# Meta-token projections of w_in: a padded stationary tile in float32 instead of split moving columns

## The edit

The meta columns are zero-padded from 16 to 32 per 128-row tile and kept in float32 (`um`), and they become the stationary operand. The split weights, read as float32, move: 256 columns (two chunks) at a time, first whi, then wlo. The eight 128-row tiles go to four groups of 32 output partitions of one bank, two tiles to each, so 16 products make a part. ScalarE copies the part out, and a product with `msel`, a 128x16 matrix of four stacked identities, sums the four groups and, where wanted, turns the result. Chunks 1 and 5 are no longer marked in `chunk_done` on their own: their mark comes with that of chunk 2 or 6. The turning of the meta values in `turn_keys` is gone, and `state_parts` takes the meta block last.

```diff
@@ -64,7 +64,8 @@
-WITH_META = ["gk", "lr", "gv", "sk", "sv"]
+META_AFTER = {0: (0, 1), 2: (1, 2), 6: (5, 2), 13: (12, 2), 15: (14, 2)}
+DONE_LATER = [1, 5]
 IN2 = ([("q", P * j) for j in range(8)] + [("k", D + P * j) for j in range(7)] + [("v", 2 * D + P * j) for j in range(8)]
@@ -152,8 +153,8 @@
         xlo = sb("xlo", [P, KT, T], F32R)
-        mhi = sb("mhi", [P, KT, META], F32R)
-        mlo = sb("mlo", [P, KT, META], F32R)
+        MW = 32
+        msel = sb("msel", [P, META])
         hidhi = sb("hidhi", [P, 2, T], F32R)
@@ -174,7 +175,7 @@
         small = sb("small", [P, 256])
-        um = sb("um", [P, KT, META])
+        um = sb("um", [P, KT, MW])
@@ -322,15 +323,14 @@
         mk = msc[:, 0:32].rearrange("p (j t) -> p j t", j=2)
-        mvT = msc[:, 32:96].rearrange("p (j t) -> p j t", j=4)
         skm = msc[:, 96:112]
-        svmT = msc[:, 112:128]
         skmrot = msc[:, 128:144]
...
         vm = tl(21)[0:META, :]
+        mp_lr, mp_gk, mp_s, mp_gv = tl(9)[:, 0:RANK], tl(7)[:, 0:256], tl(7)[:, 256:512], tl(8)
         svm = tl(24)[0:META, 272:400]
@@ -581,8 +581,6 @@
                     hi(1 + kt // 2)
-            act.wait_ge(s("um_ready"), 1)
-            A_(mhi[:, :, :], um[:, :, :], ACT.Copy).then_inc(s("start_copied"), 1)
@@ -641,9 +639,25 @@
                     A_(kdT[:, 2 * q:2 * q + 2, :], bank[4 + q][:, :].rearrange("p (c k) -> p c k", c=2), ACT.Copy)
-                A_(kdmT, bank[6][0:META, 0:256], ACT.Copy)
-                A_(svm, bank[6][0:META, 256:384], ACT.Copy)
-                A_(vm, bank[7][0:META, :], ACT.Copy).then_inc(s("kt_out"), 1)
+                A_(kdmT, bank[6][0:META, 0:256], ACT.Copy).then_inc(s("kt_out"), 1)
+
+            def meta_part(dst, c0):
+
+                A_(dst, bank[3][:, c0:c0 + dst.shape[1]], ACT.Copy).then_inc(s("meta_out"), 1)
+
+            def meta_sum(n):
+
+                act.wait_ge(s("meta_sum"), n)
+                if n == 1:
+                    ins = A_(lrT[:, 0:META], bank[3][0:RANK, 272:288], ACT.Copy)
+                elif n == 2:
+                    ins = A_(mk, bank[3][:, 0:2 * META].rearrange("p (j t) -> p j t", j=2), ACT.Copy)
+                elif n == 3:
+                    A_(svm, bank[3][0:META, 256:384], ACT.Copy)
+                    ins = A_(skm, bank[3][:, 384:384 + META], ACT.Copy)
+                else:
+                    ins = A_(vm, bank[3][0:META, :], ACT.Copy)
+                ins.then_inc(s("meta_out"), 1)
@@ -654,7 +668,6 @@
-            nmeta = 0
             for c, (name, c0) in enumerate(IN1):
@@ -663,6 +676,9 @@
                     continue
+                if c == 1:
+                    meta_sum(1)
+                    soft_gate()
                 if c == 5:
@@ -671,22 +687,13 @@
                     take_turned()
+                    meta_sum(4)
                 if c == 18:
...
                 j = sum(1 for x in IN1[:c] if x[0] == name)
-                if name == "gv":
-                    for jj in (j - 1, j):
-                        A_(mvT[:, jj, :], bank[3][:, nmeta * META:(nmeta + 1) * META], ACT.Copy)
-                        nmeta += 1
-                elif name in WITH_META:
-                    pm = bank[3][:, nmeta * META:(nmeta + 1) * META]
-                    nmeta += 1
-                    dst = {"gk": lambda: mk[:, j, :], "lr": lambda: lrT[:, 0:META],
-                           "sk": lambda: skm, "sv": lambda: svmT}[name]()
-                    A_(dst, pm[0:RANK] if name == "lr" else pm, ACT.Copy)
                 if name == "gk":
@@ -708,11 +715,14 @@
                 ins.then_inc(s("in1_out"), 1)
+                if c in META_AFTER:
+                    meta_part(*{0: (mp_lr, 256), 2: (mp_gk, 0), 6: (mp_s, 256), 13: (mp_gv[:, 0:256], 0),
+                                15: (mp_gv[:, 256:512], 256)}[c])
+                if c in (3, 7):
+                    meta_sum(c // 3 + 1)
                 if c == SV_TURN:
...
                     A_(sv, bank[(sl + 1) % 3][:, :].rearrange("p (b v) -> p b v", b=NB), ACT.Copy).then_inc(s("in1_out"), 1)
-                if c == 1:
-                    soft_gate()
                 if c == 4:
@@ -1134,11 +1144,46 @@
                 pe.wait_ge(s("const_loaded"), 16 * 13)
+                g = [wgu[:, j * P:(j + 1) * P] for j in range(2)]
                 for j in range(2):
-                    g = wgu[:, j * P:(j + 1) * P]
-                    mm(bank[5 + j][:, :], g, lrT[:, META:], start=True, stop=True)
-                    ins = mm(bank[7][:, j * META:(j + 1) * META], g, lrT[:, 0:META], start=True, stop=True)
+                    mm(bank[5 + j][:, :], g[j], lrT[:, META:], start=True, stop=True)
+                pe.wait_ge(s("meta_out"), 2)
+                for j in range(2):
+                    ins = mm(bank[7][:, j * META:(j + 1) * META], g[j], lrT[:, 0:META], start=True, stop=True)
                 ins.then_inc(s("z_ready"), 1)
+
+            def meta_parts(c):
+
+                c0, n = META_AFTER[c]
+                if c == 0:
+                    pe.wait_ge(s("um_ready"), 2)
+                else:
+                    pe.wait_ge(s("meta_out"), {2: 2, 6: 4, 13: 6, 15: 7}[c])
+                col, N = {0: (256, RANK), 2: (0, 256), 6: (256, 256), 13: (0, 256), 15: (256, 256)}[c]
+                for half in range(2):
+                    for x in (whi, wlo):
+                        for g in range(4):
+                            kt = 4 * half + g
+                            v = (x[:, 0, kt * P:kt * P + N] if n == 1 else
+                                 x[:, c0 % SPLITS:c0 % SPLITS + 2, kt * P:(kt + 1) * P]).bitcast(F32)
+                            ins = mm(bank[3][32 * g:32 * g + 32, col:col + N], um[:, kt, :], v,
+                                     start=(half == 0 and x is whi), stop=(half == 1 and x is wlo), skip_group_check=True)
+                return ins
+
+            def meta_sums(n):
+
+                pe.wait_ge(s("meta_out"), (1, 3, 5, 8)[n - 1])
+                if n == 1:
+                    ins = mm(bank[3][0:RANK, 272:288], mp_lr, msel[:, :], start=True, stop=True)
+                elif n == 2:
+                    for j in range(2):
+                        ins = mm(bank[3][:, j * META:(j + 1) * META], mp_gk[:, j * P:(j + 1) * P], msel[:, :], start=True, stop=True)
+                elif n == 3:
+                    mm(bank[3][:, 384:384 + META], mp_s[:, 0:P], msel[:, :], start=True, stop=True)
+                    ins = mm(bank[3][0:META, 256:384], msel[:, :], mp_s[:, P:2 * P], start=True, stop=True)
+                else:
+                    ins = mm(bank[3][0:META, :], msel[:, :], mp_gv, start=True, stop=True)
+                ins.then_inc(s("meta_sum"), 1)
@@ -1167,17 +1212,16 @@
                 for j in range(2):
-                    nc.tensor.transpose(bank[6][0:META, j * P:(j + 1) * P], kdm[:, j, :], ident[:, :])
-                nc.tensor.transpose(bank[6][0:META, 256:384], svmT, ident[:, :])
-                pe.wait_ge(s("in1_out"), in1_slot(15) + 1)
-                for j in range(4):
-                    ins = nc.tensor.transpose(bank[7][0:META, j * P:(j + 1) * P], mvT[:, j, :], ident[:, :])
+                    ins = nc.tensor.transpose(bank[6][0:META, j * P:(j + 1) * P], kdm[:, j, :], ident[:, :])
                 ins.then_inc(s("kt_done"), 1)
...
+                meta_sums(4)
                 pe.wait_ge(s("kt_out"), 1)
-                for n in range(NB):
+                for n in (1, 2, 3, 0):
+                    if n == 0:
+                        pe.wait_ge(s("meta_out"), 9)
                     for j in range(2):
@@ -1207,17 +1250,13 @@
                     ins = project(c, out) if c else project_turning(c, out)
-                if name in WITH_META:
-                    if nmeta == 0:
-                        pe.wait_ge(s("xm_ready"), 1)
-                    else:
-                        pe.wait_ge(s("in1_out"), sl)
-                    for cc in range(c, c + 1 + (name in PAIRED)):
-                        pm = bank[3][:, nmeta * META:(nmeta + 1) * META]
-                        nmeta += 1
-                        for kt in range(KT):
-                            ins = three(pm, *w(cc, kt), mhi[:, kt, :], mlo[:, kt, :], kt == 0, kt == KT - 1)
-                ins.then_inc(chunk_done, 2 if name in PAIRED else 1)
+                last = c + paired
+                if last in META_AFTER:
+                    ins = meta_parts(last)
+                if c not in DONE_LATER:
+                    ins.then_inc(chunk_done, 2 if paired or c - 1 in DONE_LATER else 1)
+                if c in (1, 3, 7):
+                    meta_sums(c // 3 + 1)
                 if c == SV_TURN:
@@ -1629,6 +1668,7 @@
             V.memset(ones[:, :], 1.0)
+            V.memset(um[:, :, :], 0.0)
             V.memset(eps[:, 0:1], EPS1)
@@ -1654,10 +1694,11 @@
             g = par[:, pcol["norm_mix_w"]:pcol["norm_mix_w"] + KT]
-            V.tensor_tensor(um[:, :, :], bank[3][:, 0:P].rearrange("p (k t) -> p k t", k=KT),
```

(6 more changed lines are left out.)

## The program it belongs to

```python
def first_block(x, meta_tokens, norm_mix_w, w_in, ...):
    meta = jnp.broadcast_to(meta_tokens[None].astype(x.dtype), (B, N_META, D_MODEL))   # 16 x 1024
    h = jnp.concatenate([meta, x], axis=1)                                             # 528 x 1024
    ...
def hybrid_layer(h, ...):
    u = rmsnorm(h, norm_mix_w)
    proj = u @ w_in                                   # gq gk gv gr glr sq sk sv
    ...
    o_gla = gla_mixer(gq, gk, gv, gr, glr, ...)       # meta rows of gk, gv, glr form the first state
    o_swa = swa_mixer(sq, sk, sv, sinks, pos)         # every token also attends to meta rows of sk, sv
    return h + ...
def second_block(...):    # adaptive norm, two FFNs, attention and mLSTM; the change does not touch it
    ...
```

## Where the time went without the edit

| What | Value |
|---|---|
| Median of 3 runs | 2131.11 us (2129.26 to 2132.83) |
| Profiled execution | 2136.99 us, its span 2135.2 us |
| PE busy | 2015.4 us (94%) |
| DVE busy | 1155.2 us (54%) |
| ACT busy | 781.9 us (37%) |
| Chain that ended last | PE 83%, DVE 9%, ACT 5%, issue 2% |
| Mean granted TensorE clock | 0.966 |

### Its profile

How to read it: one execution, slowest core, us unless ns; L and a number is a source line. 1 busy time by engine, 2 the same in 40 slices (tenths; PEclk the granted TensorE clock), 3 DMA queues, 4 the chain that set the end, 5 groups by cost and what they waited for, 6 DMA issues and landing times.

```text
span 2135.2 us, 25369 instructions
## 1 busy us (share of the span) xinstructions
PE 2015.4 (94%) x9487; PEld 1628.3 (76%) x9487; DVE 1155.2 (54%) x1692; ACT 781.9 (37%) x1327; POOL 408.8 (19%) x339
## 2 busy tenths in 40 slices
PE   7998789999999999999999999988899989999996
PEld 6897367888887878888888877766666768888885
DVE  4556448667656765434555254466534754454443
ACT  5424533323233322222332345545646432222222
POOL 3000007999501595000000000033000000000000
PEclk8999799999999999999999999999999999999998
DMA  5221025666532464333335333323124523333331
GB/s 150 70 66 40 0 79 181 214 196 206 157 98 59 146 209 120 97 98 98 98 105 136 103 117 105 103 89 107 52 89 134 162 60 108 91 92 94 97 98 49
DMA packets 275142, 233.59 MB, mean 109 GB/s; under 512 B 16679, under 2 KB 248482, under 8 KB 274520
## 3 DMA queue, kind: packets, MB, share of 16 engines
q1 hardware_dynamic: 255216, 164.19, 26.4%
q0 software_dynamic: 18224, 62.91, 9.3%
q10 hardware_dynamic: 1624, 5.45, 1.1%
HBM read 215.41 MB, written 12.58 MB: 107 GB/s over the span
## 4 chain that ended last, share of the span: by engine, by line
PE 83%; DVE 9%; ACT 5%; issue 2%; DMA 0%; ACTq 0%; POOL 0%; SPq 0%; DVEq 0%
PE bank L1032 25%; PE bank L1033 24%; PE bank L1034 24%; DVE wlo L1586 1%; ACT whi L515 1%; PE bank L1157 1%; PE bank L1503 1%; ACT arena L730 1%; PE bank L1521 1%; DVE hidlo L1926 1%; PE bank L1379 1%; DVE arena L1833 1%; PE bank L1498 1%; PE bank L1387 1%; ACT arena L877 1%
## 5 line engine op out<-in xcount | busy, mean ns | idle before, releaser
L1032 PE MATMUL bank<-xhi,whi 128*128 128x512 f32 x1768 | 704.5, 398 | 25.1 <-DVE xlo L1592 14.1
L1033 PE MATMUL bank<-xlo,whi 128*128 128x512 f32 x1768 | 696.3, 394 | 0.0
L1034 PE MATMUL bank<-xhi,wlo 128*128 128x512 f32 x1768 | 696.0, 394 | 0.0
L1586 DVE TENSOR_TENSOR wlo<-stage,whi 128x1024 fp32r<-128x1024 f32 x309 | 403.1, 1315 | 240.9 <-ACT whi L515 240.3
L515 ACT ACTIVATE whi<-stage 128x1024 fp32r<-128x1024 f32 x309 | 321.2, 1050 | 432.4 <-PE bank L1034 421.6
L1032 PEld LDWEIGHTS bank<-xhi,whi 128*128 128x128 f32 x1768 | 337.6, 191 | 103.4 <-issue 28.8
L1034 PEld LDWEIGHTS bank<-xhi,wlo 128*128 128x128 f32 x1768 | 336.7, 190 | 71.7
L1033 PEld LDWEIGHTS bank<-xlo,whi 128*128 128x128 f32 x1768 | 337.6, 191 | 68.1
L1901 DVE SCALAR_TENSOR_TENSOR H<-bank,sc,H 128x512 f32<-128x512 f32 x304 | 219.8, 749 | 86.3 <-PE bank L1034 86.2
L1032 PE MATMUL bank<-hidhi,whi 128*128 128x512 f32 x608 | 241.1, 397 | 8.3 <-DVE hidlo L1926 8.1
L1033 PE MATMUL bank<-hidlo,whi 128*128 128x512 f32 x608 | 238.0, 391 | 0.0
(11 more groups left out here) (388 smaller groups left out, 1975.1 us busy)
## 6 DMA issues: line engine op xcount, KB each, us to landing
arena<-in_w_ada POOLq DMA_DIRECT2D x72, 512.0 KB, 3.9
stage<-in_w_in SPq DMA_DIRECT2D x71, 512.0 KB, 3.8
stage<-in_w_ff SPq DMA_DIRECT2D x64, 512.0 KB, 4.5
stage<-in_w_gate SPq DMA_DIRECT2D x44, 512.0 KB, 4.6
stage<-in_w_up SPq DMA_DIRECT2D x44, 512.0 KB, 3.8
stage<-in_w_down SPq DMA_DIRECT2D x44, 512.0 KB, 3.8
arena<-arena ACTq DMA_DIRECT2D x16, 256.0 KB, 5.4
stage<-in_w_proj_a SPq DMA_DIRECT2D x8, 512.0 KB, 3.9
```

Of the source, the lines that this page charges most:

```text
L1032: mm(out, sh, mh, start=start, stop=False, **kw)
L1033: mm(out, sh, ml, start=False, stop=False, **kw)
L1034: return mm(out, sl, mh, start=False, stop=stop, **kw)
L1586: V.tensor_tensor(wlo[:, static % SPLITS, :], stage[:, static % STAGES, :], whi[:, static % SPLITS, :].bitcast(F32), ALU.subtract).then_in ...
```

## Measured

New time over old: 0.9964, so close to no change.

The changed kernel takes 2124.52 us (median of 20 runs, 2119.71 to 2131.35), the kernel before 2131.81 us (median of 20 runs, 2122.12 to 2138.43). The ratio is 0.9964, with a 95% interval of 0.9953 to 0.9975: 0.36% less time by the ratio.

A forecast was written before the change was run, and what follows sets the result against it. TensorE was taken to bound the stage. Net products 12.5 us, less 6 us of wait and 3 us of clock, plus 3 us behind the gate, gave 6.5 us of gain: 2124 us, range 2115 to 2136.

The forecast's parts named there:

- The cheaper products: Input projection on TensorE: 24 meta products of a chunk at 2.67 us removed, parts for two chunks at 2.2 us added.
- the strongest way to the other side: Meta parts on TensorE: the four groups do not run side by side, parts cost 28 us, not 9; about 2143 us.
- The net of products: Input projection on TensorE: products and transposes removed, less parts, lr part and sums added; 12.5 us of gain.
- the small part of lr: Added float32 products for lr on TensorE: 1.5 us of cost.
- the sums: Added products on TensorE that sum the four partition groups: 2 us of cost.
- the transposes that go: Turning of keys: five transposes removed, about 1 us of gain.
- The wait at the second level: Ahead of level(1), behind chunk 6: 5.9 us hidden before, from chunk 5's late mark, become a bare wait of 6 us.
- The clock behind the wait: TensorE behind the wait ahead of level(1): the clock will probably fall and cost 3 us more.
- The slow stretch behind the low-rank gate: Slow products behind the low-rank gate, 0.63 us each, may vanish as light work ahead shortens; 3 us of gain, an estimate.

## Looking back

### Why the prediction was right

The forecast was 2124 us, and 2124.52 us was measured. The main cause of the outcome: the meta products became much cheaper because four partition groups of TensorE run side by side, and about half of that was given back by one wait of 6.11 us that the change itself makes, together with the slower products behind it.

The cheaper products. The forecast took a chunk's 24 meta products at 2.67 us and a part for two chunks at 2.2 us, from a pace of 0.98 us for two float32 products of 512 columns in two groups. A part took 1.9 us; four products of 256 columns started 0.43 us apart. With all tiles in one group the four took 1.73 us, and the kernel took 2144.85 us, slower than the kernel before at 2133.88 us in the same set of runs. That was also the case named as the strongest way to the other side, at 2143 us; it did not occur.

The net of products. 12.5 us were forecast, with 9 us of cost for the parts, 1.5 us for the small part of lr and 2 us for the sums. By the distances of the starts, the removed meta products held 23.9 us, the four parts took 7.5 us, the lr part 0.37 us (33.46 to 33.83 us in the changed kernel) and the sums 2.0 us. That leaves 14.0 us, and with the transposes that go, counted at 1 us in the forecast, about 15 us: 2 us more than forecast. TensorE's busy time fell by 14.4 us, in which slower and faster clock is mixed.

The wait at the second level. The change marks chunk 5 done only with chunk 6; VectorE does the split of chunk 9 ahead of the select that `level(1)` needs. The forecast read a bare wait of 6 us from the old trace's distances; the trace shows 6.11 us. Three runs show the cause. With the select moved ahead of that split in the changed kernel, the wait vanished, the stretch from `level(0)` to `level(2)` shrank from 25.17 to 17.62 us, and the kernel took 2114.43 us, 0.9897 of the kernel before. The same move in the kernel before brought nothing (2133.61 us against 2133.88 us). With only the split of chunk 9 held back until chunk 6 was done, the kernel before got a wait of 5.59 us, and that stretch grew from 17.87 to 25.45 us.

The clock behind the wait. 3 us were forecast. `level(1)` took 3.41 us and not 2.06 us, and the products of chunk 7 started at full pace, so the cost was 1.4 us: this term was mis-sized by a factor of two.

The slow stretch behind the low-rank gate. 3 us of gain were guessed. The gate ran 0.5 us faster, its new summing product included (2.41 us from that product to the next chunk, against 2.88 us), and the products of chunk 2 took 7.27 us against 8.17 us, so 1.4 us came of it. The stretch did not vanish; the clock was low for less of it.

Missed altogether were terms of opposite sign. First, the clock was also low in the kernel before behind the pairs of gv chunks, whose meta products lasted some 5.3 us: `level(7)` took 3.64 us there and 2.06 us after, a gain of 1.6 us, and `turn_keys` ran at 0.53 of the full clock before and at full clock after. From `turn_keys` to the work behind chunk 16 the distance shrank by 2.14 us, of which about 1 us is the transposes, a forecast term.

Second, `linear_out` now waits 3.23 us and not 1.51 us for VectorE, and runs slowly behind that: 8.45 us and not 7.05 us. The distance to its start, from the start of the work behind chunk 16, grew by 2.87 us, of which the summing product, a forecast term, is 0.97 us. So 1.9 us of wait and 1.4 us of slow products were not forecast. In the traces VectorE begins its last split ahead of `linear_out` 4.55 us after the start of that work and not 1.68 us. Most of that is its own backlog: the rotation, which it does in both kernels, ended 7.8 us after the start of `turn_keys` and not 2.0 us. ScalarE, which first waits for the last summing product, copies the meta values and loads a table before it turns to chunk 16, adds only the last 0.76 us. That chain is read from the traces; no run took it apart.

The missed gains, about 2.7 us, and the missed cost, 3.3 us, nearly cancel. Of the forecast terms, too, the errors cancel in part: 2 us too little for the products, 1.6 us too much for the slow products behind the wait, and 1.6 us too much gain behind the gate. The stage gained 7.95 us in the profiles where 6.5 us were forecast. So the mechanism was right in its two main parts, and that the forecast met the measured time within 0.5 us is luck: single terms were off by 1.6 to 3.3 us, and the stretch from the output projection to the end, the same instructions in every kernel of this study, took from 1861.6 to 1871.0 us from one profile to the next.

### What to carry to other kernels

A narrow product whose cost is its weight load and not its columns (here weight loads filled 5.28 of 5.30 us of the 16-column products) is worth turning round: with the narrow side stationary and padded to 32 columns, four tiles share the array, here 0.43 us for four where one group takes 1.73 us, and without the groups the same turn loses. When a change lets two pieces of work share one release of a buffer, look at what stands behind the later refill in the in-order queues of the other engines; here moving one select ahead of that refill was worth 7.55 us of the stage, as much as the change had brought. Look at each idle gap of TensorE twice, once for its length and once for the slower products behind it.

### What the runs showed of the hardware

Four float32 products with a 128x32 stationary tile, 256 moving columns and four different groups of 32 output partitions of one bank start 0.43 us apart as a set of four; in one group a single one takes 0.43 us. The groups cost nothing against each other that the trace can show, although each has its own moving data.

TensorE need not be idle for the clock to fall. Before, products with 16 moving columns followed each other every 0.11 us for 5.3 us with PE shown as busy throughout (139.7 to 145.0 us), and the next 3.5 us had a granted clock of 0.53. After, 1.9 us of packed products stood there and the clock stayed at 1.00. It also stayed at 1.00 behind 6.9 us of the same products in one group, so it was not the shorter time alone. One chunk's 2.67 us of 16-column products was followed by a full clock in the kernel before (`level(0)` and `level(1)` at 2.06 us), but once, in the kernel before with the select moved, by 0.67 and 2.90 us for `level(0)`.
